# Decay work of a gated recurrence done tile by tile, and another place for the modulation chunks

## What was changed

1. The gate tensor `F` keeps its size, but its four (token or context, direction) blocks now lie as tokens forward, tokens backward, context backward, context forward; `gates(d, head)` picks the token and context tile of one direction and head.
2. `decay(f)` runs for each of the eight gate tiles as soon as its sigmoid is there: the gate's scale, the context's running product, one minus the gate for tokens and context, and the context key times the running product. The two query products run after gate chunks 3 and 5, the key sum after chunk 5.
3. `SIDE` says how many `ada_hi` chunks follow each `w_in` chunk. Before, one follows chunk 3, two each follow 4 to 7, one each 8 to 14. Now one each follows 3 to 9 and 16, two each 17 and 18, and four follow 19, just ahead of `w_a`.
4. GpSimd sets the two edge columns of `XS` after its third low part instead of its eighth.

```diff
-SIDE = {3: 1, 4: 2, 5: 2, 6: 2, 7: 2, **{i: 1 for i in range(8, 15)}}
+SIDE = {**{i: 1 for i in range(3, 10)}, 16: 1, 17: 2, 18: 2, 19: 4}
...
-    F = area("F", [P, 2, 2, NH, T], 32)
+    F = area("F", [P, 4, NH, T], 32)
...
+    def gates(d, head):
+        step = (3 - 2 * d) * NH
+        return F[:, :, :, :].rearrange("p b a t -> p (b a) t")[:, d * NH + head:d * NH + head + step + 1:step, :]
...
-        for q in range(2, 8):
-            low(q)
-        e.wait_ge(s["h1_hi"], 16)
-        e.wait_ge(s["h1_lo"], 16)
+        low(2)
+        e.wait_ge(s["h1_hi"], 8)
+        e.wait_ge(s["h1_lo"], 8)
...
-        def decay():
-            for n, (x, d) in enumerate(((1, 0), (1, 1), (0, 0), (0, 1))):
-                e.wait_ge(s["f_gate"], 4 * d + 4)
-                e.tensor_scalar(K[:, x, d, :, :], F[:, x, d, :, :], -1.0, 1.0, ALU.mult, ...
-            ...
-            for d in range(2):
-                for head in range(NH):
-                    ...
-                    e.tensor_tensor_scan(o, i0, ones[:, 0:T - 1], 1.0, ALU.mult, ALU.mult).then_inc(s["scan"], 1)
-                ...
-                e.tensor_tensor(K[:, 1, d, :, :], K[:, 1, d, :, :], XS[:, d, :, :], ALU.mult).then_inc(s["k_ctx"], 1)
-            ...
+        def decay(f):
+            d, head = f // 4, f % 4
+            pair = gates(d, head)
+            e.wait_ge(s["f_sig"], f + 1)
+            e.tensor_scalar(pair, pair, LB1[:, head:head + 1], LB[:, head:head + 1], ALU.mult,
+                            ALU.add).then_inc(s["f_gate"], 1)
+            ...
+            e.tensor_tensor_scan(o, i0, ones[:, 0:T - 1], 1.0, ALU.mult, ALU.mult).then_inc(s["scan"], 1)
+            e.tensor_scalar(K[:, :, d, head, :], pair, -1.0, 1.0, ALU.mult, ALU.add).then_inc(s["one_minus"], 1)
+            e.wait_ge(s["scan"], f + 1)
+            e.wait_ge(s["one_minus"], f + 1)
+            e.tensor_tensor(K[:, 1, d, head, :], K[:, 1, d, head, :], XS[:, d, head, :],
+                            ALU.mult).then_inc(s["k_ctx"], 1)
...
                 for j in range(2):
-                    f = 2 * (i - 2) + j
-                    ...
-                    e.tensor_scalar(F[:, :, d, head, :], ...).then_inc(s["f_gate"], 1)
+                    decay(2 * (i - 2) + j)
+            if i in (3, 5):
+                queries(i // 2 - 1)
             if i == 5:
-                decay()
+                key_sum()
```

More of the change, by code:

```diff
@@ L424, in gpsimd @@
             e.tensor_tensor(HN[:, 1, 0:n, :], HN[:, 1, 0:n, :], HN[:, 1, n:2 * n, :], ALU.add).then_inc(s["sum_c"], 1)
-        for q in range(2, 8):
-            low(q)
-        e.wait_ge(s["h1_hi"], 16)
-        e.wait_ge(s["h1_lo"], 16)
+        low(2)
+        e.wait_ge(s["h1_hi"], 8)
+        e.wait_ge(s["h1_lo"], 8)
         e.memset(XS[:, 0, :, T - 1:T], 1.0).then_inc(s["xs_edge"], 1)
         e.memset(XS[:, 1, :, 0:1], 1.0).then_inc(s["xs_edge"], 1)
-        for q in range(8, len(split)):
+        for q in range(3, len(split)):
             low(q)
@@ L504, in merge_keys @@
             if li == 0:
-                e.wait_ge(s["one_minus"], 4)
+                e.wait_ge(s["one_minus"], 8)
                 e.wait_ge(s["diag"], 2)
@@ L528, in scalar @@
                     e.wait_ge(s["gemm"], starts["w_in", i] + j + 1)
-                    e.activation(F[:, :, d, head, :], product("w_in", i, j)[:, :].rearrange("p (x t) -> p x t", x=2),
+                    e.activation(gates(d, head), product("w_in", i, j)[:, :].rearrange("p (x t) -> p x t", x=2),
                                  ACT.Sigmoid).then_inc(s["f_sig"], 1)
@@ L538, in scalar @@
             elif i < 10:
-                e.wait_ge(s["k_ctx"], 2)
+                e.wait_ge(s["k_ctx"], 8)
                 project_evict("w_in", i, flat(FU[:, 2 * (i - 8):2 * (i - 8) + 2, :]), ACT.Copy, "fu_done")
@@ L877, in vector @@
         e.tensor_copy(masks[:, :, :], MASKF[:, :, :]).then_inc(s["masks_set"], 1)
-        def decay():
-            for n, (x, d) in enumerate(((1, 0), (1, 1), (0, 0), (0, 1))):
-                e.wait_ge(s["f_gate"], 4 * d + 4)
-                e.tensor_scalar(K[:, x, d, :, :], F[:, x, d, :, :], -1.0, 1.0, ALU.mult,
-                                ALU.add).then_inc(s["one_minus"], 1)
-            e.wait_ge(s["xs_edge"], 2)
-            for d in range(2):
-                for head in range(NH):
[L887 to L890, removed]
-                    e.tensor_tensor_scan(o, i0, ones[:, 0:T - 1], 1.0, ALU.mult, ALU.mult).then_inc(s["scan"], 1)
-                e.wait_ge(s["scan"], 4 * d + 4)
-                e.wait_ge(s["one_minus"], d + 1)
-                e.tensor_tensor(K[:, 1, d, :, :], K[:, 1, d, :, :], XS[:, d, :, :], ALU.mult).then_inc(s["k_ctx"], 1)
-            e.wait_ge(s["k_ctx"], 2)
-            e.wait_ge(s["q_done"], 2)
-            for d in range(2):
-                e.tensor_tensor(QF[:, 1 - d, :, :], Q[:, :, :], F[:, 0, d, :, :], ALU.mult).then_inc(s["qf"], 1)
-            e.wait_ge(s["one_minus"], 4)
@@ new lines, in decay @@
+        def decay(f):
[4 more added lines that the diff above has]
+                            ALU.add).then_inc(s["f_gate"], 1)
+            if f == 0:
+                e.wait_ge(s["xs_edge"], 2)
+            e.wait_ge(s["f_gate"], f + 1)
+            if d == 0:
+                o, i0 = XS[:, 0, head, T - 2::-1], F[:, 3, head, T - 1:0:-1]
+            else:
+                o, i0 = XS[:, 1, head, 1:T], F[:, 2, head, 0:T - 1]
+            e.tensor_tensor_scan(o, i0, ones[:, 0:T - 1], 1.0, ALU.mult, ALU.mult).then_inc(s["scan"], 1)
[4 more added lines that the diff above has]
+                            ALU.mult).then_inc(s["k_ctx"], 1)
@@ L900, in decay, with queries, key_sum @@
+        def queries(d):
+            e.wait_ge(s["q_done"], 2)
+            e.wait_ge(s["scan"], 4 * d + 4)
+            e.wait_ge(s["one_minus"], 4 * d + 4)
+            e.tensor_tensor(QF[:, 1 - d, :, :], Q[:, :, :], F[:, d, :, :], ALU.mult).then_inc(s["qf"], 1)
+        def key_sum():
+            e.wait_ge(s["one_minus"], 8)
+            e.wait_ge(s["k_ctx"], 8)
             e.tensor_tensor(KS[:, :, :], K[:, 0, 0, :, :], K[:, 0, 1, :, :], ALU.add).then_inc(s["ks"], 1)
         def blocks(d, h):
-            f = F[:, 0, d, :, :].rearrange("p a t -> p (a t)")
+            f = F[:, d, :, :].rearrange("p a t -> p (a t)")
```

## The program it belongs to

```python
mx = (silu(c) @ ada_w + ada_b).reshape(b, 1, 6, 1024)     # modulation; rows 2 to 5 are needed late
ux, uc = hx @ w_in, hc @ w_in                             # tokens and context, w_in is 1024 x 5120
def hgrn_inputs(u, lb):
    q = heads(silu(u[..., OFF_Q:OFF_Q + 512])); v = heads(u[..., OFF_I:OFF_I + 512])
    f_fwd = lb + (1 - lb) * sigmoid(u[..., OFF_FF:OFF_FF + 512])
    f_bwd = lb + (1 - lb) * sigmoid(u[..., OFF_FB:OFF_FB + 512])
    return q, v, heads(1 - f_fwd), heads(log(f_fwd)), heads(1 - f_bwd), heads(log(f_bwd))
oc, sc_f, sc_b = hgrn_bidir(*hgrn_inputs(uc, lb), 0, 0)   # only the two states are used
ox, _, _ = hgrn_bidir(*hgrn_inputs(ux, lb), sc_f, sc_b)
# scan: state <- state * f + k^T v ; out <- q state, forwards and backwards
y = (sigmoid(ga) * (fourier_mix(uf) @ w_a) + sigmoid(gb) * (readout(ox) @ w_b)) @ w_out
```

## Where the time went without the edit

| | |
|---|---|
| median of 3 runs | 802.79 us (801.47 to 807.8) |
| the profiled execution's own time | 803.1 us |
| its span | 801.3 us |
| mean granted TensorE clock | 0.967 |
| busy: PE, DVE, ACT, POOL | 751.8, 580.5, 352.2, 368.8 us |
| 1 MB chunk of `ada_hi`, of `w_a`: issue to landing | 5.1, 4.8 us |

### Profiler output for the unedited kernel

One profiled execution on the slowest core, in us unless ns is written; L12 is line 12 of the kernel. 1 busy time (PEld: TensorE's weight loads), 2 busy tenths in 40 slices (PEclk: granted clock), 3 DMA queues, 4 the chain that ended last, 5 costly groups with the idle time before them and its releaser, 6 DMA issues.

```text
span 801.3 us, 13939 instructions
## 1 busy us (share of the span) xinstructions
PE 751.8 (94%) x5892; PEld 717.7 (90%) x5892; DVE 580.5 (72%) x911; ACT 352.2 (44%) x424; POOL 368.8 (46%) x90
## 2 busy tenths in 40 slices
PE   8779979988999898999999998999799999999998
PEld 3467869988899898999999997999689999999998
DVE  5989995999602645999999998253966765556553
ACT  5443413345254255655545555433455433443331
POOL 0154542344546675888887886564627400000000
PEclk9889998999999998999999999999989999999999
DMA  9943945565324443764555544334215365445611
GB/s 375 421 159 138 343 161 219 171 220 205 133 106 158 158 159 114 287 211 166 203 180 194 207 162 160 148 113 155 105 54 203 121 255 198 171 167 202 211 53 53
DMA packets 20658, 144.61 MB, mean 180 GB/s; under 512 B 2290, under 2 KB 2546, under 8 KB 3444
## 3 DMA queue, kind: packets, MB, share of 16 engines
q1 hardware_dynamic: 20448, 143.64, 49.5%
q10 hardware_dynamic: 148, 0.07, 0.0%
HBM read 142.66 MB, written 1.05 MB: 179 GB/s over the span
## 4 chain that ended last, share of the span: by engine, by line
PE 56%; DVE 36%; issue 4%; ACT 2%; DMA 2%; SPq 0%; DVEq 0%; ACTq 0%
PE bank L1313 15%; PE bank L1315 15%; PE bank L1314 15%; DVE Y L1076 14%; DVE AL L1089 5%; PE bank L1331 3%; DVE raw L839 2%; PE bank L1421 2%; DVE F L950 1%; DMA XR<-in_xT 1%; DVE PM L1191 1%; DVE QF L913 1%; DVE XS L891 1%; DVE ada_s L785 1%; DVE wlo L359 1%
## 5 line engine op out<-in xcount | busy, mean ns | idle before, releaser
L359 POOL TENSOR_TENSOR wlo<-raw,whi 128x2048 fp32r<-128x2048 f32 (+1 forms) x79 | 362.8, 4599 | 269.6 <-ACT whi L445 266.2
L445 ACT ACTIVATE whi<-raw 128x2048 fp32r<-128x2048 f32 x107 | 204.1, 1910 | 80.2 <-PE bank L1315 46.0
L1076 DVE SCALAR_TENSOR_TENSOR Y<-bank,vec,Y 128x189 f32<-128x189 f32 (+2 forms) x352 | 121.1, 417 | 4.0 <-ACT Y L637 3.9
L1313 PE MATMUL bank<-H2h,whi 128*128 128x256 f32 x352 | 99.5, 283 | 1.7 <-DVE H2l L1052 1.7
L1314 PE MATMUL bank<-H2l,whi 128*128 128x256 f32 x352 | 99.2, 282 | 0.0
L1315 PE MATMUL bank<-H2h,wlo 128*128 128x256 f32 x352 | 99.2, 282 | 0.0
L359 DVE TENSOR_TENSOR wlo<-raw,whi 128x2048 fp32r<-128x2048 f32 (+1 forms) x33 | 72.4, 2196 | 35.0 <-ACT whi L445 35.0
L1313 PE MATMUL bank<-H1h,whi 128*128 128x256 f32 (+1 forms) x288 | 91.4, 317 | 6.6 <-issue 5.9
L1314 PE MATMUL bank<-H1l,whi 128*128 128x256 f32 (+1 forms) x288 | 89.4, 310 | 0.0
L1315 PE MATMUL bank<-H1h,wlo 128*128 128x256 f32 (+1 forms) x288 | 89.1, 309 | 0.0
L1313 PE MATMUL bank<-H4h,whi 128*128 128x256 f32 x256 | 72.0, 281 | 0.7 <-issue 0.7
(11 more groups left out here) (264 smaller groups left out, 1908.1 us busy)
## 6 DMA issues: line engine op xcount, KB each, us to landing
raw<-in_w_mlp SPq DMA_DIRECT2D x32, 1024.0 KB, 4.8
raw<-in_w_in SPq DMA_DIRECT2D x30, 1024.0 KB, 4.9
raw<-in_ffn_up SPq DMA_DIRECT2D x22, 1024.0 KB, 4.9
raw<-in_ada_hi SPq DMA_DIRECT2D x16, 1024.0 KB, 5.1
raw<-in_ffn_down SPq DMA_DIRECT2D x11, 1024.0 KB, 4.8
raw<-in_w_out SPq DMA_DIRECT2D x8, 1024.0 KB, 4.9
ada_s<-in_ada_s SPq DMA_DIRECT2D x4, 1024.0 KB, 13.8
ada_p<-in_ada_p SPq DMA_DIRECT2D x3, 1024.0 KB, 13.9
```

What stands on the lines that cost most here:

```text
L359: e.tensor_tensor(wlo[q % NHI][:, cols], raw[place[split[q]] % NRAW][:, cols], whi[q % NHI][:, cols].bitcast(F32), ALU.subtract).then_inc( ...
L445: e.activation(whi[q % NHI][:, :], raw[n % NRAW][:, :], ACT.Copy).then_inc(s["w_hi"], 1)
L1076: e.scalar_tensor_tensor(o[:, r0:r1, c0:c1], z[:, r0 + dr:r1 + dr, c0 + dc:c1 + dc], cw[:, f, tap:tap + 1], o[:, r0:r1, c0:c1], ALU.mult, ...
L1313: e.matmul(out, h[:, col:col + P], xh, start=first, stop=False, skip_group_check=True)
```

## On the chip

Run time went up by 0.98%.

The changed kernel took 810.6 us (median of four runs, 807.78 to 813.51) against 802.13 us for the kernel before: ratio 1.0098, 95% interval 1.0061 to 1.0134. It is slower by 1.0%, some 7.9 us (0.0098 x 802.13); in the profiled executions the spans are 806.0 and 801.3 us.

The account below looks back on a forecast made before the run. It took the kernel as bound by turns: TensorE in the gate projections, VectorE tighter in the levels. 802.8 - 6.1 (key wait) - 2 (clock) - 5.5 (levels) + 8 (branch-weight stall) gave about 797 us, range 788 to 805.

Parts of the forecast that it names:

- the stall with its slow clock: Before the first branch weight: TensorE stands about 8 us behind the last four chunks, perhaps one more us for the clock.
- the levels: Level stage: five chunks leave, 11.5 us of VectorE, the tighter engine; TensorE takes back only its idle 5.5 us.
- the context keys: After the gate projections: decay per gate tile removes TensorE's whole 6.1 us wait and some 2 us of slow clock.
- The chain from the readout's end to the weight: From 245.4 us: freeing 2.3, load 4.8, high part 1.9, low part about 4.6; weight ready near 259, not 251.
- 2 us of slow clock: Behind the context-key wait, 106 to 126 us, mean clock 0.83: most of it goes, some 2 us.
- The rival named in the prediction: GpSimd's low parts eat the level gain, first-branch-weight stall grows to 12 us: near 807 us; slower by over 1%: 0.10.

## Afterwards

### Why the prediction was wrong

**Main cause.** The prediction said about 797 us; the kernel took 810.6 us against 802.13. The loss is one TensorE wait of 11.8 us for the low part of the first branch weight `w_a`, plus the slower clock behind it. Loads go out in one fixed order, and the last four modulation chunks stand between the last gate projection and that weight in the ring of four buffers, and VectorE, which alone frees them, comes to them only after the readout. In a series in which the kernel before took 803.43 us, with just those four moved into the level stage the wait fell to 3.8 us and the kernel took 802.26 us (ratio 0.9982 to before); with the chunks moved as in the change but the decay left as it was, it took 814.54 us (1.0146); with the decay by tiles alone, 800.46 us (0.9964). Three terms of the forecast failed: the stall with its slow clock cost 13.6 us and not 8, the levels gave back 0.5 us and not 5.5, the context keys 4.4 us and not 8.1.

**The stall: right mechanism, too small.** The prediction foresaw this wait, in this place and for this reason, and gave it 8 us and perhaps one more for the clock. It measured 11.8 and 1.8. The chain from the readout's end to the weight was sized almost right: 13.6 us forecast, 14.1 measured (242.12 to 256.20), the load in it 4.9. What failed is the place of the readout, which was taken over from the kernel before. There it ended 5.8 us ahead of the last gate matmul (245.4 and 251.23 us); in the changed kernel it ended 2.0 us ahead (242.12 and 244.08), and these 3.8 us are nearly all of the excess. VectorE now has four modulation reductions just ahead of the readout, and one of 1.2 us was held to 5.58 beside a GpSimd low part; VectorE's readout began at 236.24, 5.0 us after TensorE began the rows for it, where before it was 1.2. With VectorE's reductions of the last four chunks left out and their buffers reloaded as soon as they had landed, the weight was asked for at 236.80 instead of 244.44 us but was usable only 9 us later, behind two chunks asked for just ahead of it; the wait was still 8.6 us and the kernel took 807.18 us (1.0059). There was no slack to absorb any of it: in the kernel before, `w_a`'s low part ended near 251.2 us and TensorE began on it at 251.49. For the clock, granted 0.50 (1.2 of 2.4 GHz) from 248 to 258 us, after TensorE had stood since 244.35: matmuls that follow 0.12 us apart at full speed stood 0.21 apart at first, and `w_a`'s first product, 4.71 us late at its first matmul, was 6.48 us late when read.

**The levels: the step whose mechanism failed.** The prediction took VectorE for the tighter engine there and let TensorE take back 5.5 us when 11.5 us of reductions left. They left (VectorE's busy time from 170 to 200 us fell from 28.91 to 23.45), and from the first level to the last the kernel gained 0.48 us (58.16 to 57.68). VectorE was busy, but the reductions were no part of what set the pace. As the timeline reads, that is a serial loop of about 10.1 us: GpSimd's low part 4.6, VectorE's held products and key products to 2.3 us after its end, ScalarE's key copy 1.2 and high part 1.9. The reductions ran beside the second half of that loop. With four chunks (eight reductions) put back there, the periods were 10.3, 10.1 and 10.1 us, as in the kernel before, and the whole stretch took 58.94 us, 1.3 more than without them. No run shortened a link of the loop itself.

**The context keys: right sign, half the size.** The prediction took off the whole wait of 6.1 us and 2 us of slow clock. The wait fell to 1.9, and the next value chunk started 5.06 us earlier, 4.4 without the 0.64 us that were there before the change acts. The last gate tile's keys were not ready 2 us after the sigmoid of 104 us but at 115.9: the gate stage's reductions and held operations push the last two tiles to 107.6, and the last key product met a low part. In the timelines of GpSimd, VectorE and TensorE of the changed kernel:

```profile
110.82 4.84 POOL L364 TENSOR_TENSOR wlo<-raw,whi 128x2048 fp32r<-128x2048 f32 x1 [10.56 <-ACT whi L449]
111.34 4.61 DVE L900 TENSOR_TENSOR K<-K,XS 128x256 f32<-128x256 f32 x1
116.00 3.03 PE L1348 MATMUL bank<-con,K 128*128 128x128 f32 x16 [1.89 <-DVE K L900]
```

The product takes 0.43 us alone; it took 4.61 and ended 0.3 us behind the low part. The Trainium skill, "SBUF — State Buffer", section "Who interferes with whom", says that a VectorE instruction with two SBUF inputs contends with a GpSimd instruction that reads SBUF, and that one blocks for the whole of the other. The trace agrees: this product has both inputs in SBUF and lost 4.2 us, while VectorE's copies of a level, whose data come from PSUM, took 0.74 us at 162.29 beside a low part that ran from 162.21.

**The sum.** Predicted -6.1 - 2 - 5.5 + 8 = -5.6. By the marks of the traces: -0.6 already at the start, -4.4 keys, -0.5 levels, -1.6 between the last level and the last gate matmul (not foreseen; from 200 to 224 us the granted clock was 0.93 in the kernel before and 1.00 in the changed one), +11.8 and +1.8 at `w_a`: +6.5. The two profiled executions end only 4.7 us apart (806.0 and 801.3), so some 1.8 us is made up later in them; the medians say about 7.9. The four runs of the changed kernel lie between 807.78 and 813.51 us and the profiled one is the fastest, so what the slower ones add is in neither trace and stays open. The rival named in the prediction, a longer stall and a level gain eaten up by GpSimd's low parts (807 us), was the nearer one, though the level gain was not eaten: it was never there.

### What to carry to other kernels

A busy engine need not set the pace: before counting work taken off it as a gain, follow one period round the loop of waits and see whether that work is a link in it. In a ring of buffers filled in order, ask of each filler chunk who frees it and what that engine does first; a chunk with a slow consumer delays whatever needs its buffer next. Idle time of the consumer further on is no reason to put such chunks just ahead of a load with no slack.

### What the runs showed of the hardware that was not expected

A load of 1 MB, 4.8 us from issue to landing as a rule, became usable only 9 us after its issue when two other such loads had been issued in the 0.9 us ahead of it and a further one 0.5 us behind it. That was with VectorE's reductions of the last four chunks left out; from 238 to 246 us the mean busy share of the 16 DMA engines was 1.01 there, and they moved 427 GB/s.

The hold between GpSimd and VectorE works both ways. A low part that takes 4.6 us took 5.64 in the changed kernel when it began just behind a reduction (timeline of VectorE, then of GpSimd):

```profile
94.58 1.21 DVE L843 CUSTOM_DVE_ANT_0 raw<-raw,CB 128x1024 f32<-128x1024 f32 x1
95.72 5.62 DVE L843 CUSTOM_DVE_ANT_0 raw<-raw,CB 128x1024 f32<-128x1024 f32 x1
```

```profile
94.62 5.64 POOL L364 TENSOR_TENSOR wlo<-raw,whi 128x2048 fp32r<-128x2048 f32 x1 [4.98 <-ACT whi L449]
```

It lost 1 us beside the first reduction, and the second reduction then ended 1.1 us behind it, as if it had waited for its end.
